# Skip products of the chunked scan grouped ahead of the head products, in a hybrid decoder step on eight cores

## The chip, the cores and the metric

The kernel runs on all 8 NeuronCores of one Trainium2 chip, the same program on each. A core has its own TensorE (PE; weight loads are shown apart as PEld), VectorE (DVE), ScalarE (ACT), GpSimd (POOL) and SyncE (SP, which issues DMAs). Each core works on one prompt sequence of 2048 positions and on 16 of the 128 short sample sequences. The metric is device microseconds of the slowest core.

## The reference, cut to what matters

One decoder layer: a combined input projection feeds three branches, whose outputs are concatenated and projected back. The change lies in the second branch, a Mamba-2 mixer with 16 heads of 64 channels in 2 groups, computed in chunks of 128 positions:

```python
cb = jnp.einsum('bclgn,bcsgn->bclsg', cm, bm)
y_diag = jnp.einsum('bclsg,bclsgk,bcsgkp->bclgkp', cb, decay, xdt)
...
y_off = jnp.einsum('bclgn,bcgkpn,bclgk->bclgkp', cm, h_prev, jnp.exp(acum))
y = (y_diag + y_off).reshape(bsz, t, SSM_HEADS, SSM_HEAD_DIM)
...
y = y + d_skip.astype(f32)[:, None] * xs.astype(f32)
```

So the output of a chunk is a sum of three parts: what the chunk's own positions give (y_diag), what the state from earlier chunks gives (y_off), and the skip, the input times one factor for each head.

## The kernel before, in words

The scan runs over 32 steps on each core: 16 chunks for each of the two groups of 8 heads. A step is split into parts that stand in a hand-written order between other work of TensorE. `front(n+1)` transposes the inputs of the next step and computes its decay exponents (lines 835 to 841), `state(n)` makes the new state (L860), `lift(n+1)` adds to the exponents what a second exponential needs (L853, L854), and `out(n)` computes the chunk's output (L871, L875, L876). ScalarE copies and exponentiates what these leave in PSUM (L1943, L1945, L1949), VectorE multiplies and adds (L1451, L1455, L1462, L1463, L1473, L1476), and in the end gates the output of `out(n)` with L1484.

`out(n)` writes one PSUM bank of 128 rows (two heads of 64 channels) by 4 quarters of 128 positions. A quarter c holds heads 2c and 2c+1, in the lower and upper 64 rows. Each quarter takes one skip product with a full diagonal weight tile of 128 columns (L871), and for each of its two heads one product of the chunk's own part (L875) and one of the state's part (L876). Weight tiles of these are 64 columns wide, so each of them fills only a half of the rows. All products stream 128 columns. There are 20 products in one `out`.

The order of the parts is set by two functions. `third_phase()` runs steps 0 to 15, each with one to three pieces of projection work (blocks of 8 products, L750 or L887) between the parts. `fourth_phase()` runs steps 16 to 31 among the four heads of memory attention (L926, L935, L943), the gate and query projections (L750) and the group norms (L951). The third phase lies in the profile at 227 to 335 us, the fourth at 335 to 605 us. PSUM bank 4 is shared by `front` and `state`: `state(n)` waits until L1451 and L1943 have read what `front(n+1)` left there. Bank 7 belongs to `out` alone. [...]

Of the kernel before, what the change touches and what calls it, by code (L numbers as in the profile page):

```python
# [85 lines left out]
def build(table):  # L86
# [36 lines left out]
    mixT = mix[:, :].rearrange("p (c t) -> p c t", c=24)  # L123
# [7 lines left out]
    def alloc(n, dt=F32):  # L131

        off = top[0]
        top[0] += n * (4 if dt == F32 else 2)
        assert top[0] <= ARENA, top[0]
        return view(off, n, dt)
# [8 lines left out]
    diagD = alloc(8 * 128, BF16).rearrange("p (c t) -> p c t", c=8)  # L145
# [12 lines left out]
    Gd = [alloc(1024, BF16) for i in range(2)]; eR = [alloc(1024, BF16) for i in range(2)]  # L158
    xsbm = [alloc(640, BF16) for i in range(2)]; xdtE = [alloc(512, BF16) for i in range(2)]
# [8 lines left out]
    def bank(b, n=1):  # L168
        return pp[:, b * 512:(b + n) * 512]
# [118 lines left out]
    def wpair(kind, n, k):  # L288

        s = slot_of[(kind, 2 * n)]  # L290
        return ring[:, s * 2048:(s + 2) * 2048].rearrange("p (s k c) -> p s k c", s=2, k=8)[:, :, k, :]
# [399 lines left out]
    def tensor_program(eng):  # L691
        pe = Waiter(eng)
        e = eng

        def take(ring_, key, *freed_by, n=1):
            b, before = ps.take(ring_, key, *freed_by, n=n)
            for ev in before:
                pe.wait_ge(*ev)
            return b
# [162 lines left out]
        def out(n):  # L862
            g, i = n // 16, n % 16
            t0 = i * 128
            b = take((7,), ("yT", n), (D, ("ssd", n, "gated")))
            pe.wait_ge(*D.at("ssd", n, "cTe"))
            pe.wait_ge(*A.at("ssd", n, "hTb"))
            pe.wait_ge(*D.at("setup", "diagD"))
            for c in range(4):
                o = bank(b)[:, c * 128:(c + 1) * 128]  # L870
                e.matmul(o, diagD[:, g * 4 + c, :], mixT[:, g * 4 + c, t0:t0 + 128], start=c == 0, stop=True, skip_group_check=True)  # L871
                for hh in range(2):
                    h = 2 * c + hh
                    oh = o[hh * 64:(hh + 1) * 64, :]
                    e.matmul(oh, xsbm[n % 2][:, h * 64:(h + 1) * 64], Gd[n % 2][:, h * 128:(h + 1) * 128], start=False, stop=True, skip_group_check=True)  # L875
                    ins = e.matmul(oh, hTb[n % 2][:, h * 64:(h + 1) * 64], eR[n % 2][:, h * 128:(h + 1) * 128], start=False, stop=True, skip_group_check=True)  # L876
            ins.then_inc(*P.mark("ssd", n, "yT"))

        def memory_rows(kind, n, mt):
# [23 lines left out]
        for it in third_phase():  # L903
            if it[0] == "front":
                front(it[1] + 1)
            elif it[0] == "state":
                state(it[1])
                lift(it[1] + 1)
            elif it[0] == "out":
                out(it[1])  # L910
            elif it[0] in ("mk", "mv"):
                memory_rows(*it)
            elif it[0] == "kT":
                keys_to_columns(it[1])
            else:
                project(*it)
# [37 lines left out]
        for it in fourth_phase():  # L954
            if it[0] == "front":
                if it[1] < 31:
                    front(it[1] + 1)
            elif it[0] == "state":
                state(it[1])
                if it[1] < 31:  # L960
                    lift(it[1] + 1)
            elif it[0] == "out":
                out(it[1])
            elif it[0] == "scores":
                scores(*it[1:])
            elif it[0] == "turn":
                turn(*it[1:])
            elif it[0] == "attend":
                attend(*it[1:])
            elif it[0] in ("square", "gated", "exp"):  # L970
                pass
            elif it[0] == "mean":
                mean_squares(*it[1:])
            elif it[0] == "mg" and it[2] < 4:
                project(*it)
            else:
                project(*it, banks=HIGH)


        for g in range(2):  # L980
            pe.wait_ge(*D.at("ssd", 15 + 16 * g, "hT"))
            b = take(SEVEN, ("final", g), (A, ("ssd", "final", g)))
            for a in range(4):
                ins = e.transpose(bank(b)[:, a * 128:(a + 1) * 128], hT[:, g * 512 + a * 128:g * 512 + (a + 1) * 128], ident_f[:, :])
# [26 lines left out]
        for k, i in enumerate(V_TILES):  # L1011
            L = width(i)
            for half in range(2):
                b = take(SEVEN, ("v", i, half), (A, ("v", i, half)))
                pe.wait_ge(*loaded("v", 2 * half))
                pe.wait_ge(*loaded("v", 2 * half + 1))
                for kk in range(8):
                    ins = e.matmul(bank(b)[:L], hnT[:, kk, i * 128:i * 128 + L], wpair("v", half, kk), start=kk == 0, stop=kk == 7)  # L1018
# [215 lines left out]
        for it in last_phase():  # L1234
# [22 lines left out]
            elif it[0] == "snorm":  # L1257
                for g in range(2):
                    b = take((4, 5), ("ms", g, 4), (A, ("ynorm", g, 4, "ln")))
                    pe.wait_ge(*A.at("ynorm", g, 4, "sq"))  # L1260
                    for c in range(4):
                        ins = e.matmul(bank(b)[:, 0:64], ones_b[:, :], h0b[:, g * 256 + c * 64:g * 256 + (c + 1) * 64], start=c == 0, stop=c == 3)
# [985 lines left out]
```

## Time and profile before

| what | us |
|---|---|
| median of 3 runs | 1073.32 |
| lowest and highest run | 1068.18, 1074.28 |
| span of the profiled execution, slowest core (core 2) | 1061.6 |
| spans of the 8 cores | 1049.3 to 1061.6 |
| TensorE busy in the span | 913.4 |
| VectorE busy | 569.6 |
| ScalarE busy | 565.6 |

The span runs from the first to the last instruction of a core, and is the only time that the profile gives of its execution. A run's time has some microseconds more around it: the median lies 11.7 us above the profiled span, the lowest run 6.6 us. Busy times of engines overlap each other.

### The profile page before, as it was taken

What the parts mean: (1) busy time and instruction counts of PE and PEld (TensorE: products, weight loads), DVE (VectorE), ACT (ScalarE), POOL (GpSimd) and SP (SyncE); (2) the same over time, 40 slices, a digit from 0 to 9 for tenths busy, and PEclk for the clock granted to TensorE, in tenths of its full rate; (3) what the DMA queues carried; (4) which work ended last, traced back from release to release, by engine and by line L of the source; (5) the groups of instructions that cost most, each with busy time, mean ns of one, the idle gap of its engine ahead of it and who ended that gap; (6) DMA issues with size and microseconds to landing.
All of it is one profiled execution on the core that took longest, in us unless ns stands there. A gap on an engine that the chain in (4) does not pass through costs nothing.

```text
span 1061.6 us, 18660 instructions; the slowest of 8 cores (1049.3 to 1061.6 us)
## 1 busy us (share of the span) xinstructions
PE 913.4 (86%) x6587; PEld 485.8 (46%) x6696; DVE 569.6 (54%) x968; ACT 565.6 (53%) x902; POOL 153.8 (14%) x184
## 2 busy tenths in 40 slices
PE   3589988989998688887786699999998899999987
PEld 2244454456554244444343344455555345545533
DVE  3798995246664354445457676553354353353342
ACT  4576767376666666757667443455557132322320
POOL 2200001001002000000000023311023023333310
PEclk9999999989998699999878699999999899999999
DMA  9941108239311010303000001695379939999941
GB/s 208 219 75 50 42 2 100 33 51 157 53 21 21 1 20 1 41 1 40 1 10 11 24 18 23 93 151 83 61 103 169 207 103 223 244 222 243 248 139 50
DMA packets 101575, 94.52 MB, mean 89 GB/s; under 512 B 6114, under 2 KB 83714, under 8 KB 101484
## 3 DMA queue, kind: packets, MB, share of 16 engines
q0 software_dynamic: 54832, 43.10, 31.3%
q1 hardware_dynamic: 46652, 50.22, 15.7%
q8 instruction: 56, 0.92, 0.4%
q14 instruction: 35, 0.29, 0.1%
HBM read 116.16 MB, written 20.24 MB: 128 GB/s over the span
## 4 chain that ended last, share of the span: by engine, by line
PE 60%; ACT 11%; DMA 11%; issue 8%; DVE 8%; SPq 0%; POOL 0%; DVEq 0%; ACTq 0%; POOLq 0%
PE pp L750 27%; PE pp L1136 10%; PE pp L1018 5%; DMA ring<-w_in 3%; DMA o_ssm_s<-ar 2%; ACT ar L1999 2%; PE pp L875 2%; DMA ar<-c_utri_s 2%; DMA ar<-st_ssm 2%; PE pp L871 1%; PE pp L1044 1%; DVE mix L1334 1%; PE pp L853 1%; PE pp L943 1%; PE pp L854 1%
## 5 line engine op out<-in xcount | busy, mean ns | idle before, releaser
L750 PE MATMUL pp<-hn,ring 128*128 128x512 bf16 (+1 forms) x1703 | 350.3, 355 | 24.8 <-DMA ring<-w_in 9.4
L750 PEld LDWEIGHTS pp<-hn,ring 128*128 128x128 bf16 x1760 | 152.5, 99 | 190.7 <-issue 42.9
L1334 DVE SCALAR_TENSOR_TENSOR mix<-pp,ar,mix 128x509 f32<-128x509 f32 (+1 forms) x144 | 97.9, 744 | 22.2 <-ACT mix L1818 21.6
L1136 PE MATMUL pp<-hn,mix 128*128 128x512 bf16 (+1 forms) x413 | 95.2, 379 | 0.4
L592 POOL TENSOR_TENSOR ar<-ar 128x1 f32<-128x1 f32 (+1 forms) x53 | 37.5, 707 | 365.0 <-DVE ar L1682 131.7
L1675 DVE TENSOR_TENSOR ar<-pp,ar 128x512 f32<-128x512 f32 (+1 forms) x34 | 23.2, 691 | 108.6 <-PE pp L1136 108.6
L1136 PE MATMUL pp<-ring,mix 128*128 128x512 bf16 (+1 forms) x281 | 70.2, 392 | 6.5 <-DVE mix L1784 3.6
L585 POOL DMA_DIRECT2D ring<-w_in x27 | 23.9, 889 | 323.3 <-PE pp L750 289.8
L1136 PEld LDWEIGHTS pp<-hn,mix 128*128 128x128 bf16 (+1 forms) x420 | 41.5, 99 | 49.5 <-issue 0.7
L1018 PE MATMUL pp<-ring,hn 128*128 128x512 bf16 (+1 forms) x272 | 60.9, 383 | 0.5 <-ACT mix L2021 0.5
L1818 ACT ACTIVATE mix<-pp,ar 128x509 f32<-128x509 f32 (+1 forms) x48 | 37.4, 779 | 40.3 <-PE pp L750 39.9
L1949 ACT ACTIVATE ar<-pp 128x1024 bf16<-128x1024 f32 x32 | 32.8, 1026 | 36.5 <-PE pp L854 36.3
L2100 ACT ACTIVATE hn<-ar 128x1024 bf16<-128x1024 f32 (+1 forms) x17 | 18.0, 1057 | 62.8 <-DVE ar L1675 62.5
L853 PE MATMUL pp<-ar 96*128 96x512 bf16 x64 | 27.3, 427 | 25.2 <-ACT ar L1945 15.3
L750 PE MATMUL pp<-hn,mix 128*128 128x512 bf16 (+1 forms) x220 | 46.0, 360 | 0.4 <-issue 0.2
L1136 PEld LDWEIGHTS pp<-ring,mix 128*128 128x128 bf16 (+1 forms) x300 | 29.0, 101 | 36.7 <-issue 9.5
L1018 PEld LDWEIGHTS pp<-ring,hn 128*128 128x128 bf16 (+1 forms) x272 | 26.7, 100 | 33.9 <-issue 4.0
L2062 ACT ACTIVATE ar<-pp 128x512 f32<-128x512 f32 (+1 forms) x34 | 20.1, 598 | 39.6 <-PE pp L1018 38.4
L1862 ACT ACTIVATE mix<-pp 128x512 bf16<-128x512 f32 (+1 forms) x40 | 20.3, 524 | 33.3 <-PE pp L750 33.3
L1622 DVE TENSOR_TENSOR ar<-ar 128x512 bf16<-128x512 bf16 (+1 forms) x40 | 15.1, 379 | 39.9 <-ACT ar L1884 38.8
L1462 DVE TENSOR_TENSOR ar<-ar 128x1024 bf16<-128x1024 bf16 x32 | 22.1, 690 | 26.7 <-ACT ar L1949 26.7
L1529 DVE SCALAR_TENSOR_TENSOR mix<-mix,ar 128x512 bf16<-128x512 bf16 x32 | 21.9, 748 | 24.8 <-ACT ar L2023 20.6
(307 smaller groups left out, 1657.8 us busy)
## 6 DMA issues: line engine op xcount, KB each, us to landing
ring<-w_in POOLq DMA_DIRECT2D x27, 512.0 KB, 11.0
ar<-x_p SPq DMA_DIRECT2D x20, 512.0 KB, 8.3
ar<-ck POOLq DMA_DIRECT2D x16, 512.0 KB, 6.1
ar<-cv POOLq DMA_DIRECT2D x16, 512.0 KB, 8.9
y_p<-ar SPq DMA_DIRECT2D x16, 512.0 KB, 6.5
mix<-x_p SPq DMA_DIRECT2D x12, 512.0 KB, 7.6
ar<-st_ssm SPq DMA_DIRECT2D x22, 256.0 KB, 7.9
o_ssm_s<-ar SPq DMA_DIRECT2D x22, 256.0 KB, 6.8
```

The costliest lines, as they stand in the source:

```text
L585: e.dma_start(out=wview(kind, n), in_=w_src(kind, n).rearrange("(k p) c -> p k c", p=128)).then_inc(*W.mark(stage, kind, n))
L592: e.tensor_tensor(st[:L, col + 2:col + 3], st[:L, col + 1:col + 2], half_c[:L, :], ALU.pow).then_inc(*(G.mark("v", i) if stage == "v" else ...
L750: ins = e.matmul(bank(b)[:, 0:n], w[:, k, (c % 2) * 128:(c % 2) * 128 + 128], hnT[:, k, lo:lo + n], start=k == 0, stop=k == 7)
L853: e.matmul(o, Tr[0:96, t0:t0 + 128], sel3[0:96, 16 + g * 8 + half * 4:20 + g * 8 + half * 4].unsqueeze(2).to_broadcast([96, 4, 128]), star ...
L1018: ins = e.matmul(bank(b)[:L], hnT[:, kk, i * 128:i * 128 + L], wpair("v", half, kk), start=kk == 0, stop=kk == 7)
L1136: ins = e.matmul(bank(b)[:L], mixT[:, k, i * 128:i * 128 + L], wout(k, half), start=k == 0, stop=k == 23)
L1334: e.scalar_tensor_tensor(to, row[:, 0:509 + kk] if q == 0 else row[:, kk:kk + 509], cwc[:, c, 1 + kk:2 + kk], to, ALU.mult, ALU.add).then_ ...
L1462: e.tensor_tensor(head3(Gd[n % 2]), head3(Gd[n % 2]), cbm[:, :].unsqueeze(1).to_broadcast([128, 8, 128]), ALU.mult).then_inc(*D.mark("ssd" ...
L1529: ins = e.scalar_tensor_tensor(y, y, cols[:, 4 * g + c:4 * g + c + 1], RS[g][:, 0:n], ALU.mult, ALU.mult)
L1675: e.tensor_tensor(x[:L, half * 512:(half + 1) * 512], bank(ps.of("out", i, half))[:L], x[:L, half * 512:(half + 1) * 512], ALU.add).then_i ...
L1818: e.activation(acc[u % 5][:, 0:given(q)[1]], bank(b)[:, 0:512] if q == 0 else bank(b)[:, 3:512], AF.Identity, bias=cwc[:, c, 0:1], scale=c ...
L1949: e.activation(Gd[n % 2][:, :], bank(ps.of("R", n), 2), AF.Exp).then_inc(*A.mark("ssd", n, "G"))
```

## The change

The skip products of the four quarters are issued first, all four in turn. Then come the sixteen products with half-width weights, quarter by quarter; within a quarter both heads' products of the chunk's own part, then both heads' of the state's part. Operands, sizes, PSUM addresses, waits and the semaphore are as before.

```diff
+            y = bank(b)
             for c in range(4):
-                o = bank(b)[:, c * 128:(c + 1) * 128]
-                e.matmul(o, diagD[:, g * 4 + c, :], mixT[:, g * 4 + c, t0:t0 + 128], start=c == 0, stop=True, skip_group_check=True)
-                for hh in range(2):
-                    h = 2 * c + hh
-                    oh = o[hh * 64:(hh + 1) * 64, :]
-                    e.matmul(oh, xsbm[n % 2][:, h * 64:(h + 1) * 64], Gd[n % 2][:, h * 128:(h + 1) * 128], start=False, stop=True, skip_group_check=True)
-                    ins = e.matmul(oh, hTb[n % 2][:, h * 64:(h + 1) * 64], eR[n % 2][:, h * 128:(h + 1) * 128], start=False, stop=True, skip_group_check=True)
+                e.matmul(y[:, c * 128:(c + 1) * 128], diagD[:, g * 4 + c, :], mixT[:, g * 4 + c, t0:t0 + 128], start=c == 0, stop=True, skip_group_check=True)
+            for c in range(4):
+                for part, of in ((xsbm[n % 2], Gd[n % 2]), (hTb[n % 2], eR[n % 2])):
+                    for h in (2 * c, 2 * c + 1):
+                        hh = h % 2
+                        ins = e.matmul(y[hh * 64:(hh + 1) * 64, c * 128:(c + 1) * 128], part[:, h * 64:(h + 1) * 64], of[:, h * 128:(h + 1) * 128],
+                                       start=False, stop=True, skip_group_check=True)
             ins.then_inc(*P.mark("ssd", n, "yT"))
```

TensorE's instructions at the first `out` of the third phase stood as follows before: the last product of `lift(1)`, the first quarter with its five products, and the skip product of the second quarter (`pp` is PSUM, `ar` an arena in SBUF, `mix` the branch outputs; 64x128 is a product into 64 rows).

```order
L854 MATMUL pp<-ar 128x512
L871 MATMUL pp<-mix,ar 128x128
L875 MATMUL pp<-ar 64x128
L876 MATMUL pp<-ar 64x128
L875 MATMUL pp<-ar 64x128
L876 MATMUL pp<-ar 64x128
L871 MATMUL pp<-mix,ar 128x128
```

In the changed kernel TensorE has at the same place the rows below, up to the products of `front(2)`. All sixteen half-width products now have one line, 876; later lines of the file have moved down by one.

```order
L854 MATMUL pp<-ar 128x512
L871 MATMUL pp<-mix,ar 128x128 x4
L876 MATMUL pp<-ar 64x128 x16
L835 MATMUL pp<-ar,mix 128x128 x4
L836 MATMUL pp<-ar 128x128
```

What moved: three of the four full-width products have gone ahead of the first half-width one, so that a block of 4 and a block of 16 stand where 1 and 4 took turns four times.

The second place is the first `out` of the fourth phase on TensorE. Before, its last quarter and what follows it (a gate projection of 64 columns and `front(18)`) stood so.

```order
L871 MATMUL pp<-mix,ar 128x128
L875 MATMUL pp<-ar 64x128
L876 MATMUL pp<-ar 64x128
L875 MATMUL pp<-ar 64x128
L876 MATMUL pp<-ar 64x128
L750 MATMUL pp<-hn,ring 128x64 x8
L835 MATMUL pp<-ar,mix 128x128 x4
```

In the changed kernel it reads, with the norm's products ahead of it:

```order
L952 MATMUL pp<-ar 128x512 x4
L871 MATMUL pp<-mix,ar 128x128 x4
L876 MATMUL pp<-ar 64x128 x16
L750 MATMUL pp<-hn,ring 128x64 x8
L835 MATMUL pp<-ar,mix 128x128 x4
```

Here too only the order inside `out` is new; what stands ahead of it and behind it is the same. Nothing moves on another engine, and no instruction is added or removed.

## Rows read from the trace of the kernel before

**Rows 1.** The profile's page: span, TensorE's busy time, granted clock in 40 slices.

```profile
span 1061.6 us, 18660 instructions; the slowest of 8 cores (1049.3 to 1061.6 us)
...
PE 913.4 (86%) x6587; PEld 485.8 (46%) x6696; DVE 569.6 (54%) x968; ACT 565.6 (53%) x902; POOL 153.8 (14%) x184
...
PEclk9999999989998699999878699999999899999999
```

**Rows 2.** Busy time by stage: third phase, fourth phase, one `out` of each.

```profile
core 2: us, PE busy (x) PEld busy (x) DVE busy (x) ACT busy (x) POOL busy (x), PEclk, DMA share, GB/s
...
227.00:335.00 108.00, 103.69 (x930) 63.06 (x944) 73.53 (x122) 68.13 (x95) 13.38 (x12) 1.00 0.49 70
335.00:605.00 270.00, 203.34 (x1364) 105.85 (x1386) 139.91 (x212) 179.77 (x314) 5.26 (x6) 0.85 0.10 13
...
341.10:343.44 2.34, 2.34 (x21) 1.06 (x19) 0.00 (x0) 1.97 (x2) 0.00 (x0) 0.50 0.00 0
280.03:281.61 1.58, 1.58 (x22) 0.87 (x20) 0.33 (x2) 1.32 (x2) 0.00 (x0) 1.00 0.00 0
```

**Rows 3.** The chain that ended last, third phase, by line (share of the stretch).

```profile
by line: PE pp L750 30.5%; PE pp L875 8.0%; DMA o_mv<-mix 8.0%; DMA o_mk<-mix 6.8%; PE pp L871 6.0%; PE pp L853 5.5%; PE pp L841 5.3%; PE pp L854 5.1%; PE pp L835 3.7%; PE pp L887 3.2%; issue 2.6%; PE pp L876 2.5%; PE pp L860 2.1%; ACT ar L
```

**Rows 4.** The same chain in the fourth phase.

```profile
by line: PE pp L750 23.1%; issue 11.5%; ACT ar L1999 7.6%; PE pp L943 4.3%; ACT L1874 3.5%; PE pp L875 3.4%; ACT L1945 3.4%; PE pp L926 3.1%; DVE mix L1521 2.7%; PE pp L935 2.7%; PE pp L871 2.6%; ACT ar L2006 2.6%; PE pp L951 2.5%; PE pp L8
```

**Rows 5.** Timeline of TensorE, one `out` of the third phase: start, length, operation.

```profile
280.03 0.22 PE L871 MATMUL pp<-mix,ar 128*128 128x128 bf16 x1
280.18 0.25 PE L875 MATMUL pp<-ar 128*64 128x128 bf16 x2
280.26 0.23 PE L876 MATMUL pp<-ar 128*64 128x128 bf16 x2
280.41 0.23 PE L871 MATMUL pp<-mix,ar 128*128 128x128 bf16 x1
...
281.61 0.40 PE L835 MATMUL pp<-ar,mix 128*128 128x128 bf16 x4
281.84 0.22 PE L836 MATMUL pp<-ar 128*128 128x128 bf16 x1
```

**Rows 6.** Timeline, weight loads and products of line 1170: 64-column weights in turn.

```profile
837.22 0.63 PE L1170 MATMUL pp<-ar 128*64 128x128 bf16 x8
...
L1170 PEld LDWEIGHTS pp<-ar x8: 106/110/110, 837.2 to 837.6; 128*64 128x64 bf16 x8
L1170 PE MATMUL pp<-ar x8: 219/219/243, 837.2 to 837.6; 128*64 128x128 bf16 x8
```

**Rows 7.** The same of line 1190, whose sixteen alternate between the two halves.

```profile
854.39 0.44 PE L1190 MATMUL pp<-ar 96*64 96x64 bf16 x16
...
L1190 PE MATMUL pp<-ar x16: 195/195/217, 854.4 to 854.6; 96*64 96x64 bf16 x16
```

**Rows 8.** Timeline of TensorE, the first `out` of the fourth phase, at the lower clock.

```profile
341.10 0.31 PE L871 MATMUL pp<-mix,ar 128*128 128x128 bf16 x1
341.34 0.32 PE L875 MATMUL pp<-ar 128*64 128x128 bf16 x2
341.45 0.32 PE L876 MATMUL pp<-ar 128*64 128x128 bf16 x2
...
343.19 0.32 PE L876 MATMUL pp<-ar 128*64 128x128 bf16 x2
343.44 0.61 PE L750 MATMUL pp<-hn,ring 128*128 128x64 bf16 x8
343.87 0.61 PE L835 MATMUL pp<-ar,mix 128*128 128x128 bf16 x4
344.27 0.31 PE L836 MATMUL pp<-ar 128*128 128x128 bf16 x1
```

**Rows 9.** Products of L875 by stage: count, busy, mean ns; third phase, then fourth.

```profile
L875 PE MATMUL pp<-ar 128*64 128x128 bf16 x128 | 16.0, 243 | 0.0
...
L875 PE MATMUL pp<-ar 128*64 128x128 bf16 x128 | 17.8, 271 | 0.0
```

**Rows 10.** Timeline of VectorE behind that `out` of the third phase, and TensorE's L860.

```profile
281.48 0.69 DVE L1462 TENSOR_TENSOR ar<-ar 128x1024 bf16<-128x1024 bf16 x1 [1.25 <-ACT ar L1949]
282.09 0.69 DVE L1463 TENSOR_TENSOR ar<-ar 128x1024 bf16<-128x1024 bf16 x1
282.69 0.69 DVE L1484 TENSOR_TENSOR mix<-pp,mix 128x512 bf16<-128x512 f32 x1
283.29 0.28 DVE L1451 CAST ar<-pp 128x128 bf16<-128x128 f32 x1
...
284.13 0.38 PE L860 MATMUL pp<-ar 128*128 128x512 bf16 x1
```

**Rows 11.** Longest waits of TensorE, then of ScalarE, in the fourth phase: us, times, longest.

```profile
PE pp L853 <- ACT ar L1945: 13.6, 5, 3.4
PE pp L926 <- ACT ar L1999: 9.4, 4, 4.0
...
ACT ar L1949 <- PE pp L854: 30.2, 9, 8.3
ACT mix L1862 <- PE pp L750: 27.6, 10, 3.6
```

## Prediction

> **What bounds the kernel now.** I read the page first: TensorE is busy in 86% of the span, far ahead of the next engine, and its granted clock dips in the middle of the span and hardly elsewhere [rows 1]. Busy time is an average over stages, so the two stages in which the changed part runs come next, in the table by stage [rows 2]. [...]
>
> The chain of waits tells how much of `out` lies on the path. In the third phase its three lines hold 6.0 + 8.0 + 2.5 = 16.5% of 108 us, 17.8 us [rows 3]. One `out` takes 1.58 us there, from its first product at 280.03 to the next part at 281.61 [rows 5], the sixteen take 25.3 us, and so 70% of them are on the path. The rest stands beside two stores of the memory keys and values (6.8 and 8.0%), for which ScalarE waits. In the fourth phase two of the lines hold 2.6 + 3.4 = 6.0% [rows 4]; the row ends ahead of the third line, to which I give the same proportion as in the third phase (2.5 to 14.0), and so 7.1% of 270 us, 19.2 us. One product of L875 lasts 243 ns at the full clock [rows 9] and 0.32 us at the lower one [rows 8]; the fourth phase's mean of 271 ns [rows 9] then makes it 6 of 16 steps at the lower clock and 10 at the full. Those take 10 × 1.58 + 6 × 2.34 = 29.8 us (2.34 from 341.10 to 343.44, [rows 8]), and 64% are on the path.
>
> **What the change does to one `out`.** Nothing is added or removed; TensorE has the same 20 products, in another order. So I price the steps between starts. In the timeline of an `out` [rows 5] a skip product starts at 280.03, the first pair of half-width products 0.15 us later, the second pair 0.08 after that, and the next skip product 0.15 to 0.16 behind it: 0.40 us for each quarter, four times. The two products of L875 start together (x2 with a length of 0.25 us, where one lasts 0.243), and so do those of L876, though in the program L876 of the first head stands between. The two halves of the rows are therefore worked on side by side already, and the new order within a quarter buys nothing. What it does buy are the steps between widths. In the products that follow, four full-width ones in turn start 0.23 us / 4 = 0.057 us apart (281.61 to 281.84). So a step from full to half width, or back, costs 0.16 instead of 0.06 us, and an `out` has eight of them: four in, three between quarters, and one to the next part. The change leaves two.
>
> What a pair costs behind another pair, several times in turn, this `out` never shows. The nearest row is L1170: eight products with 64-column weights and 128 streamed columns, 0.63 us in all, the last lasting 0.22, so seven steps in 0.41 us, 0.059 us each [rows 6]. They all stand in one half. L1190 has sixteen that alternate between the halves, with 64 columns: 0.44 us, less 0.195 for the last, is 15 steps of 0.016 us, 0.033 for a pair [rows 7]. So alternation costs nothing, and 128 columns a pair should come at 0.059. The other end is the 0.08 us that a second pair takes today.
>
> The new `out` at the full clock: three steps between skip products, 0.17; to the first pair, 0.16; seven steps between pairs, 0.41; to the next part, 0.16. That is 0.90 us against 1.58, and saves 0.68 us. With 0.08 for every pair it is 0.17 + 0.16 + 0.56 + 0.16 = 1.05 and saves 0.53. At the lower clock [rows 8]: skip products come 0.10 us apart (343.87 to 344.27 for four), the first pair 0.24 behind, pairs 0.11 apart, the next part 0.25 behind the last pair: 0.30 + 0.24 + 0.77 + 0.25 = 1.56 against 2.34, and saves 0.78.
>
> The weight load of a 64-column product takes 110 ns, longer than the step of 0.059 us, and still L1170 keeps that step: its loads lie under the products ahead of them [rows 6], which gives the 0.90. [...]
>
> **The sum.** Third phase: 16 × 0.68 = 10.9 us less work, 70% on the path, 7.6 us. TensorE then meets waits that it now just misses. The tightest that I find is `state`, which must wait for L1451: behind the `out` at 280.03 VectorE goes without a pause through L1462, L1463, L1484 and L1451 until 283.57, and L860 starts at 284.13 [rows 10]. That start would move to 283.45 and be held until 283.57, a loss of 0.12 us; only where no projection work stands between `lift` and `out`, as here and in the first step, is it that close. I take 7.4 us. Fourth phase: 10 × 0.68 + 6 × 0.78 = 11.5 us less work, 64% on the path, 7.4 us. Here TensorE waits for ScalarE and ScalarE for TensorE, in turn (13.6 us for L1945, 9.4 for L1999; the other way 30.2 and 27.6, [rows 11]). An `out` done sooner starts the next `front` and ScalarE's exponentials sooner, unless ScalarE is still busy with the attention; it is busy in two thirds of this stage, but waits for TensorE about as often as it is waited for. I keep two thirds, 4.9 us; that share is a choice, not read from a row. Together 12.3 us.
>
> Made against the profiled execution: 1061.6 − 12.3 = 1049.3 us of span, and with the 11.7 us that the median of the runs lies above that span, 1061 us. What follows the fourth phase runs behind TensorE's progress and moves forward as a whole. A measurement of this kernel can tell about 0.5%, 5.4 us, from no change.
>
> **The rivals.**
> - *The whole saving counts* (0.16). Paths that were beside the chain were so by little, and every `out` pays: 10.9 + 11.5 = 22.4 us, 1051 us. For it speaks that TensorE is busy in 96% of the third phase; against it, that in the fourth it idles in a quarter of the time.
> - *The gain turns into waits* (0.11). The time saved is idle time in front of L853, L926 and L951 in the fourth phase, and half is lost in the third to ScalarE and VectorE; or TensorE, less busy, gets the lower clock more often. Then 3.8 us are left (half of 7.6), 1069.5 us, no change that could be told. The waits of [rows 11] speak for it, the 0.56 us of room at L860 against it.
> - *A pair pays its weight load whatever is ahead of it* (0.03). Then a pair costs 0.16 as behind a skip product, and an `out` 0.17 + 0.16 + 7 × 0.16 + 0.16 = 1.61 us, against 1.58: no change, 1074 us. The 0.08 between pairs today and the 0.059 of L1170 speak against it. [...]
> - *Alternating halves stops the array* (0.04), so that every half-width product pays a step of 0.16 us: 0.17 + 16 × 0.16 + 0.16 = 2.89 us, 1.31 more than now; on the path for about 21 of 32 steps (70% and 64%), 28 us, 1101 us, slower. It decides from a step of about 0.09 us for each single product on: 0.17 + 0.16 + 15 × 0.09 + 0.16 = 1.84, 0.26 more, 5.6 us in all. Against it stands L1190, which alternates at 0.016 us; its products are only 64 columns long.
>
> **How the numbers follow.** The forecast, 1061 us, has 0.66. Its own range is 1055 to 1065. At the upper end pairs take 0.08 us, so that the third phase gives 16 × 0.53 × 0.70 = 5.9 us, and of the fourth's (10 × 0.53 + 6 × 0.78) × 0.64 = 6.4 us only a third is kept: 8 us. At the lower end the whole 15 us of the path count, and half of the 7.4 us that lie beside it. The range that should hold 8 in 10 reaches on to the case in which every `out` counts and to the one in which waits take most: 1051 to 1070. Faster by over 0.5% are the forecast and the first rival, 0.82; within 0.5% the second and the third, 0.14; slower the fourth, 0.04.
>
> **What would show it.** In the timeline of the changed kernel an `out` of the third phase takes 0.90 us from its first skip product to L835; the four skip products stand 0.06 us apart, and the pairs 0.06. If pairs stand 0.08 apart, the saving is 0.53; if 0.16, the third rival holds; if the two products of a pair don't start together, the fourth. TensorE's busy time falls by some 20 us, VectorE's and ScalarE's stay. The third phase, 108 us long, becomes 100 to 101 at a clock of 1.00, with new idle time ahead of L860 and L853; the fourth becomes some 5 us shorter, with more waiting of TensorE for ScalarE. I would be wrong if the clock in the fourth phase fell from 0.85, or if the third phase turned out to be held by the stores of keys and values.

## Result and the profile after

The changed kernel takes 1053.6 us (median of 4 runs, 1051.9 to 1057.85) against 1071.36 us of the kernel before, a ratio of 0.984 (95% interval 0.98 to 0.9881). Run again with five rounds, beside experiments, it comes to 0.987 (0.9851 to 0.989), 13.9 us on the 1067.46 us of before there. The page of the profiled execution answers to [rows 1]; core 5 is now the slowest.

```profile
span 1050.4 us, 18769 instructions; the slowest of 8 cores (1042.7 to 1050.4 us)
...
PE 901.5 (86%) x6696; PEld 480.6 (46%) x6696; DVE 569.2 (54%) x968; ACT 564.4 (54%) x902; POOL 153.2 (15%) x184
```

TensorE's busy time is 12 us less in this row; the other engines' is the same within about 1 us. That fall is understated: 109 matmul records are missing on core 2, which the page of before shows, and none on core 5. On the six cores whose traces are complete (all but 2 and 4) the median falls from 920.9 to 898.9 us, by 22 us. The timeline of TensorE at one `out` of the third phase answers to [rows 5], and that of the first `out` of the fourth phase, at the lower clock, to [rows 8]; the granted clock is 1.00 over the one and 0.50 over the other. Columns are start, length, engine, line, operation.

```profile
237.36 0.39 PE L871 MATMUL pp<-mix,ar 128*128 128x128 bf16 x4
237.68 0.64 PE L876 MATMUL pp<-ar 128*64 128x128 bf16 x16
238.25 0.40 PE L835 MATMUL pp<-ar,mix 128*128 128x128 bf16 x4
...
338.69 0.63 PE L871 MATMUL pp<-mix,ar 128*128 128x128 bf16 x4
339.26 1.06 PE L876 MATMUL pp<-ar 128*64 128x128 bf16 x16
340.25 0.61 PE L750 MATMUL pp<-hn,ring 128*128 128x64 bf16 x8
```

From the first skip product to the next part an `out` now takes 238.25 − 237.36 = 0.89 us, where it took 1.58, and 1.56 us at the lower clock, where it took 2.34. Eight pairs lie in 0.64 us, less 0.22 for the last: seven steps of 0.06. The weight loads of the same `out`, from the timeline of PEld:

```profile
237.25 0.32 PEld L871 LDWEIGHTS pp<-mix,ar 128*128 128x128 bf16 x4
237.68 0.48 PEld L876 LDWEIGHTS pp<-ar 128*64 128x64 bf16 x16
238.25 0.23 PEld L835 LDWEIGHTS pp<-ar,mix 128*128 128x128 bf16 x4
```

The first load of L871 starts at 237.25, 0.11 us ahead of its product at 237.36. The first loads of L876 and of L835 start with their products, at 237.68 and 238.25. So at both changes of width in this `out` the load isn't brought forward under the product before it. That this is what a step between widths loses is read from these records, not tried by itself. The sixteen loads of L876 lie in 0.48 us, under the products.

The table by stage answers to [rows 2]; its stretches run from the first `out` of a phase on this core to that of the next, or to the product behind the last `out`. Columns are as there.

```profile
230.50:338.70 108.20, 98.85 (x950) 61.42 (x949) 73.14 (x121) 72.21 (x102) 13.10 (x12) 0.95 0.48 69
338.70:591.20 252.50, 188.53 (x1381) 101.90 (x1379) 136.78 (x208) 174.54 (x307) 5.25 (x6) 0.89 0.10 13
```

The same stretches of the kernel before, on its slowest core:

```profile
227.54:341.10 113.56, 105.47 (x933) 63.54 (x948) 73.56 (x121) 72.97 (x102) 13.38 (x12) 0.99 0.46 66
341.10:604.94 263.84, 200.97 (x1358) 105.11 (x1380) 139.28 (x211) 174.88 (x307) 5.26 (x6) 0.86 0.11 13
```

On these two cores TensorE has 12.4 us less to do in the fourth phase and idles 64.0 us where it idled 62.9, as if nearly all of it came off the stage. But a missing record counts as idle time, so core 2 makes the idle time of before too long. In the mean of the eight cores (2 and 4 lack the same records before and after), over the phase as the table of the experiments bounds it, busy time falls by 15.1 us (218.1 to 203.0), idle time grows by 6.4 (61.9 to 68.4), and the phase is 8.7 us shorter (280.0 to 271.4). The granted clock on core 5 is 0.89, not lower than the 0.86 of before on core 2; by the clock records of the eight cores 61.8 us of the phase ran at the lower level, a granted clock of 0.50, in the mean, before 74.2. In the third phase core 5 fell to a clock of 0.95 and is, with core 3, the longest of the eight; so stages are compared below by the median of the eight cores. The chain of waits, third phase, which answers to [rows 3]:

```profile
by line: PE pp L750 31.0%; PE pp L888 9.5%; DMA o_mv<-mix 7.5%; PE pp L876 6.3%; PE pp L841 6.2%; PE pp L853 5.8%; PE pp L854 5.7%; PE pp L835 4.4%; PE pp L860 3.3%; issue 3.3%; PE pp L871 2.5%; ACT ar L1950 2.0%; DVE mix L1501 1.9%; DVE ar
```

The lines of `out` hold 6.3 + 2.5 = 8.8% of the third phase, where they held 16.5%. The longest waits in the fourth phase, of TensorE and then of ScalarE (us in all, times, longest), answer to [rows 11]:

```profile
PE pp L860 <- DVE ar L1452: 12.2, 8, 2.8
PE pp L927 <- ACT ar L2000: 9.8, 4, 4.0
PE pp L853 <- ACT ar L1946: 7.3, 5, 1.5
...
ACT mix L1863 <- PE pp L750: 24.8, 10, 4.5
ACT ar L1950 <- PE pp L854: 24.2, 8, 7.6
```

These can't be held against [rows 11] line by line. Core 2's trace lacks 14 of the 32 records of L860, and a wait ahead of a missing record is put down to the next line, L853. On core 0, which has all records, the two waits stood as follows before (first two lines) and after:

```profile
PE pp L860 <- DVE ar L1451: 11.4, 7, 2.8
PE pp L853 <- ACT ar L1945: 7.3, 5, 1.5
...
PE pp L860 <- DVE ar L1452: 11.4, 7, 2.8
PE pp L853 <- ACT ar L1946: 7.3, 5, 1.5
```

So `state`'s wait for VectorE in the fourth phase was there before the change, and neither of the two changed; the 13.6 us that [rows 11] has for L853 are 7.3 here. For ScalarE, the 30.2 us of [rows 11] take in a wait ahead of 341.10; over the stretch compared here core 2 has this before:

```profile
ACT mix L1862 <- PE pp L750: 27.6, 10, 3.6
ACT ar L1949 <- PE pp L854: 25.2, 8, 8.3
```

The wait for L854 is thus about what it was (24.2 for 25.2); the one for L750 fell from 27.6 to 24.8.

### The profile page after: what moved, and what is told of

The parts are those of the page before. It is cut to its first block, busy times and chain, and to the rows that moved or that the text cites. A ratio compares the mean times of both kernels' runs of the same rounds, so it can differ in the third digit from the quotient of the medians.

```text
span 1050.4 us, 18769 instructions; the slowest of 8 cores (1042.7 to 1050.4 us)
## 1 busy us (share of the span) xinstructions
PE 901.5 (86%) x6696; PEld 480.6 (46%) x6696; DVE 569.2 (54%) x968; ACT 564.4 (54%) x902; POOL 153.2 (15%) x184
## 4 chain that ended last, share of the span: by engine, by line
PE 62%; ACT 11%; DMA 9%; DVE 8%; issue 8%; SPq 1%; POOL 0%; DVEq 0%; ACTq 0%; POOLq 0%
PE pp L750 28%; PE pp L1137 12%; PE pp L1019 4%; DMA ring<-w_in 3%; ACT ar L2000 2%; DMA ar<-st_ssm 2%; DMA ar<-c_utri_s 2%; PE pp L888 1%; PE pp L1045 1%; PE pp L876 1%; DVE mix L1335 1%; DMA o_ssm_s<-ar 1%; PE pp L853 1%; PE pp L854 1%; PE pp L944 1%
## 5 line engine op out<-in xcount | busy, mean ns | idle before, releaser
L750 PE MATMUL pp<-hn,ring 128*128 128x512 bf16 (+1 forms) x1760 | 356.7, 355 | 22.0 <-DMA ring<-w_in 10.2
L750 PEld LDWEIGHTS pp<-hn,ring 128*128 128x128 bf16 x1760 | 151.7, 99 | 189.5 <-issue 39.7
L1137 PE MATMUL pp<-ring,mix 128*128 128x512 bf16 (+1 forms) x300 | 73.4, 394 | 5.0 <-DVE mix L1785 3.6
L750 PE MATMUL pp<-hn,mix 128*128 128x512 bf16 (+1 forms) x224 | 46.4, 362 | 0.0
L1686 DVE SCALAR_TENSOR_TENSOR ar<-ar 128x1024 f32<-128x1024 f32 (+1 forms) x17 | 27.9, 1640 | 13.8 <-POOL ar L592 13.8
L1530 DVE SCALAR_TENSOR_TENSOR mix<-mix,ar 128x512 bf16<-128x512 bf16 x32 | 21.9, 746 | 24.8 <-ACT ar L2024 20.8
```

Source lines behind the costliest of these rows:

```text
L750: ins = e.matmul(bank(b)[:, 0:n], w[:, k, (c % 2) * 128:(c % 2) * 128 + 128], hnT[:, k, lo:lo + n], start=k == 0, stop=k == 7)
L1137: ins = e.matmul(bank(b)[:L], mixT[:, k, i * 128:i * 128 + L], wout(k, half), start=k == 0, stop=k == 23)
L1530: ins = e.scalar_tensor_tensor(y, y, cols[:, 4 * g + c:4 * g + c + 1], RS[g][:, 0:n], ALU.mult, ALU.mult)
L1686: e.scalar_tensor_tensor(x[:L, :], x[:L, :], st[:L, c + 2:c + 3], fgain[:L, :], ALU.mult, ALU.mult).then_inc(*D.mark("out", i, "scaled"))
```

## Experiments

The theory: what an `out` saves is changes of width, at about 0.11 us each beyond a step between equal products, eight of them before and two after. The rivals: that it is the pairing of the two heads, or the turn between operands; and, for the stages, that the saving is lost to waits. The code pieces are cuts and show the loops of `out` alone; `skip(c)` is the skip product of a quarter, `head(h, *p)` a half-width product of head h, p the chunk's part or the state's.

**Skips first, heads in turn.** One half of the change.

```diff
+            for c in range(4):
+                skip(c)
+            for h in range(8):
+                for p in parts:
+                    ins = head(h, *p)
```

> The four skip products first, as in the change, but the sixteen half-width products in the order of before (head by head, the chunk's part and then the state's). If the steps between widths are what the change saves, an out of the third phase takes 0.89 us as in the changed kernel, the two products of a pair still start together, and the ratio to before is 0.984. If the new pairing of the heads is what counts, it takes about 1.3 us or more, and the ratio is above 0.99.

```profile
238.32 0.39 PE L873 MATMUL pp<-mix,ar 128*128 128x128 bf16 x4
238.64 0.64 PE L877 MATMUL pp<-ar 128*64 128x128 bf16 x16
239.22 0.40 PE L835 MATMUL pp<-ar,mix 128*128 128x128 bf16 x4
```

An `out` takes 0.89 to 0.90 us (238.32 to 239.22 by rounded starts), as in the changed kernel. The ratio is 0.9895 (0.9854 to 0.9936), whose interval meets both of the changed kernel's. These two orders of the sixteen take the same time.

**Pairs only.** The other half.

```diff
+            for c in range(4):
+                skip(c)
+                for p in parts:
+                    for h in (2 * c, 2 * c + 1):
+                        ins = head(h, *p)
```

> The other half of the change alone: each quarter's skip product ahead of its own four, as before, but within a quarter both heads' products of one part side by side. By the steps between widths an out stays at 1.58 us and the time is that of before (ratio 0.997 to 1.003). By the pairing of the heads an out falls to about 1.2 us and the ratio to 0.99.

```profile
242.49 0.22 PE L873 MATMUL pp<-mix,ar 128*128 128x128 bf16 x1
242.64 0.30 PE L877 MATMUL pp<-ar 128*64 128x128 bf16 x4
242.88 0.23 PE L873 MATMUL pp<-mix,ar 128*128 128x128 bf16 x1
...
244.06 0.34 PE L835 MATMUL pp<-ar,mix 128*128 128x128 bf16 x3
```

1.57 us, and a ratio of 1.0004 (0.9976 to 1.0033). Pairing alone gives nothing.

**Two blocks.** Four changes of width in an `out`, between eight and two.

```diff
+            for c0 in (0, 2):
+                for c in (c0, c0 + 1):
+                    skip(c)
+                for c in (c0, c0 + 1):
+                    for p in parts:
+                        for h in (2 * c, 2 * c + 1):
+                            ins = head(h, *p)
```

> Two blocks: two skip products, eight half-width ones, and that again; half as many changes of width between before and the change (four in an out in place of eight or two). By the steps between widths an out takes 2 x (0.06 + 0.16 + 3 x 0.06 + 0.16) = 1.10 us, a saving of 0.48 of the 0.69, and the ratio is about 0.989. If only the pairing counts, it is as in the changed kernel, 0.89 us and 0.984.

```profile
235.72 0.28 PE L873 MATMUL pp<-mix,ar 128*128 128x128 bf16 x2
235.93 0.41 PE L877 MATMUL pp<-ar 128*64 128x128 bf16 x8
236.27 0.29 PE L873 MATMUL pp<-mix,ar 128*128 128x128 bf16 x2
...
236.84 0.34 PE L835 MATMUL pp<-ar,mix 128*128 128x128 bf16 x3
```

1.12 us and 0.9919 (0.9886 to 0.9952). With 0.89 for two changes and 1.58 for eight, that is 0.115 us a change in each step of the ladder.

**All half width.** The order of before, but one width throughout: each skip product is split into two with 64 weight columns.

```diff
+            for c in range(4):
+                for hh in range(2):
+                    half_skip(c, hh)
+                for h in (2 * c, 2 * c + 1):
+                    for p in parts:
+                        ins = head(h, *p)
```

> The order of before, quarter by quarter, but each skip product split into two of half width (64 of its weight columns each), so that an out has 24 products of one width and no change of width inside. If it is the change of width that costs, pairs follow each other at 0.06 us: an out from its first product to the next part takes 0.08 + 10 x 0.057 + 0.16 = 0.81 us, with 0.16 in place of 0.06 ahead of it, 0.91 in all, near the changed kernel's 0.89, and the ratio is 0.987 to 0.99. If it is the turn between operands (diagonal and input against the scan's tiles) that costs, it stays near 1.58 us and the ratio near 1.

```profile
237.11 0.25 PE L873 MATMUL pp<-mix,ar 128*64 128x128 bf16 x2
237.19 0.28 PE L878 MATMUL pp<-ar 128*64 128x128 bf16 x4
237.30 0.22 PE L873 MATMUL pp<-mix,ar 128*64 128x128 bf16 x2
237.36 0.28 PE L878 MATMUL pp<-ar 128*64 128x128 bf16 x4
...
237.90 0.40 PE L835 MATMUL pp<-ar,mix 128*128 128x128 bf16 x4
```

0.79 us inside. The change of width now stands ahead of it: the product before the first one starts 0.20 us earlier, in the changed kernel 0.11 (237.25 to 237.36), and with that difference it is 0.89 (rounded). The ratio is 0.9892 (0.9867 to 0.9916), though the operands take turns as in the kernel before and there are four products more. This settles that it is the width.

**Halves apart.** The four skip products first (not shown), then all products of the lower 64 rows, then all of the upper.

```diff
+            for hh in range(2):
+                for c in range(4):
+                    for p in parts:
+                        ins = head(2 * c + hh, *p)
```

> Skip products first, then the eight products of the lower 64 rows, then the eight of the upper. Changes of width as in the changed kernel, but neighbours in the program are now in one half. If TensorE works on both halves side by side only for products that stand near each other, the sixteen come one by one: 0.17 + 0.16 + 15 x 0.057 + 0.16 = 1.34 us for an out, a ratio of about 0.994. If it looks far enough ahead, an out stays at 0.89 us and the ratio at 0.984.

```profile
234.22 0.39 PE L873 MATMUL pp<-mix,ar 128*128 128x128 bf16 x4
234.54 0.89 PE L877 MATMUL pp<-ar 128*64 128x128 bf16 x16
235.36 0.40 PE L835 MATMUL pp<-ar,mix 128*128 128x128 bf16 x4
```

1.14 us: neither of the two. The fifteen steps take 0.89 − 0.22 = 0.67 us, where one by one they take 0.86 and in pairs 0.42. That fits an upper half that begins with the fifth of the eight lower products (0.08 + 3 × 0.057 = 0.25, and then 0.42). The single records of core 3 agree: they fall into two series of eight with like steps, the first from 234.537 on and the second from 234.791, 0.006 us after the fifth of the first (234.785). The ratio is 0.9896 (0.986 to 0.9932), somewhat better than the 0.44 us saved in an `out` would give (13.9 us for the changed kernel's 0.69 make 8.9 for 0.44, a ratio of 0.9917), but within its interval.

**The stages alone.** The new order for `n < 16` alone, and for `n >= 16` alone.

> The new order in steps 0 to 15 alone. By the prediction 7.4 us, ratio 0.993; the third phase about 7.5 us shorter (104 us from its first out to the first of the fourth), the fourth as before, 258 to 264 us. If the stores of keys and values or VectorE hold the third phase, under 4 us.

> The new order in steps 16 to 31 alone. By the prediction 4.9 us, ratio 0.9955, two thirds of what the chain of waits holds. The profile of the changed kernel shows the fourth phase 8 us shorter, so if that is this phase's own doing, 8 us and 0.9925; if the fourth phase gains only because it is entered earlier, nothing.

The third phase alone gives 0.9943 (0.9918 to 0.9968), 6.1 us; the fourth alone 0.9936 (0.9916 to 0.9956), 6.8 us; together 12.9 of the 13.9. The table has, for every kernel, the median of the eight cores in its profile: of the time from the first product of `front(0)` to that of `front(16)`, and from there to L984, the product behind the last `out`, both read from the timelines. The `out` is one at the full clock.

| kernel | `out`, us | third phase, us | fourth phase, us | ratio |
|---|---|---|---|---|
| before | 1.58 | 107.7 | 279.6 | |
| pairs only | 1.57 | 107.3 | 278.3 | 1.0004 |
| two blocks | 1.12 | 102.0 | 273.3 | 0.9919 |
| halves apart | 1.14 | 102.7 | 274.1 | 0.9896 |
| skips first, heads in turn | 0.89 | 100.5 | 271.2 | 0.9895 |
| all half width | 0.89 | 101.3 | 271.3 | 0.9892 |
| the change | 0.89 | 100.7 | 271.5 | 0.984 |
| the change, again | 0.89 | 102.5 | 271.7 | 0.987 |
| third phase alone | 0.89 / 1.58 | 99.7 | 280.7 | 0.9943 |
| fourth phase alone | 1.58 / 0.89 | 107.8 | 271.3 | 0.9936 |

Each phase is shorter in its own kernel and only there, so the fourth does not gain by being entered sooner.

**Skips before state.** The four skip products moved to the head of `state`, in front of its wait.

```diff
+        def state(n):
+            g, t0 = n // 16, n % 16 * 128
+            y = bank(take((7,), ("yT", n), (D, ("ssd", n, "gated"))))
...
+            for c in range(4):
+                e.matmul(y[:, c * 128:(c + 1) * 128], diagD[:, g * 4 + c, :], mixT[:, g * 4 + c, t0:t0 + 128], start=c == 0, stop=True, skip_group_check=True)
             pe.wait_ge(*D.at("ssd", n, "xdtE"))
```

> The changed kernel with the four skip products taken out of out and put at the head of state, where TensorE often waits for L1451 and, behind it, for L1945. Changes of width stay two for each step. If those waits cover the 0.23 us of the skips, an out takes 0.66 us and the kernel gains 0.23 us for a third to a half of the 32 steps, 2 to 4 us on the changed kernel (0.2 to 0.4%). If the skips only delay lift, and ScalarE's second exponential with it, nothing or a loss of up to 2 us.

The gain was missed: 0.9924 (0.9898 to 0.995), which is 5.7 us more than the changed kernel beside it. Its phases take 99.9 and 271.1 us, as without the move, so neither the wait that was to cover the skips nor the delay of `lift` shows in them. The extra time of its profile lies behind the scan: 72.0 us from the first product behind the last `out` to the last one of the gMLP's v projection on five of the eight cores, where most cores of the changed kernel beside it have 68.6. Why, these runs don't settle.

**Sample skips first.** The change, and the same regrouping in the sample sequences' part.

```diff
             for c in range(8):
-                o = bank(b)[:, c * 64:(c + 1) * 64]
-                e.matmul(o, diagD[:, c, :], xact_s[:, c, :], start=c == 0, stop=True, skip_group_check=True)
+                e.matmul(bank(b)[:, c * 64:(c + 1) * 64], diagD[:, c, :], xact_s[:, c, :], start=c == 0, stop=True, skip_group_check=True)
+            for c in range(8):
+                o = bank(b)[:, c * 64:(c + 1) * 64]
                 for hh in range(2):
```

> The changed kernel, and the same regrouping once more where the sample sequences' outputs are made: eight skip products of 64 columns first, then sixteen of half width. There eight groups take 0.28 us each, 2.25 us; by the steps between widths they should take about 0.21 + 0.13 + 7 x 0.033 + 0.15 = 0.72 us. It runs once, so 1.5 us on the changed kernel's time, a ratio to before of about 0.9855 where the changed kernel has 0.987, less than the runs can tell; the trace can.

```profile
851.95 0.41 PE L1205 MATMUL pp<-ar 128*128 128x64 bf16 x8
852.30 0.44 PE L1210 MATMUL pp<-hn,ar 64*64 64x64 bf16 x16
852.67 0.62 PE L1217 MATMUL pp<-ar 128*128 128x128 bf16 x8
```

852.67 − 851.95 = 0.72 us in place of 2.25, as worked out. In the whole it can't be told: 0.9879 (0.9839 to 0.9919), about the changed kernel's 0.987. No version was measurably faster than the change.

## Why the prediction was right, and where not

- *The steps between widths, and the pairs.* Right. The sum was 0.90 us for an `out` and 1.56 at the lower clock; 0.89 and 1.56 were measured. L1170 and L1190 were good neighbours: pairs follow at 0.06 us, their loads hidden. The runs with one half of the change each, with two blocks and with one width show that the change of width is the cause.
- *The third phase, 7.4 us.* Right in size: 7.0 by the medians of the change (5.2 in the second profile), 6.1 (3.4 to 8.8) in the run of this phase alone. The wait that was named for the loss was the wrong one. L860 waited for VectorE before too, which core 2's trace doesn't show: on core 0 it is 1.8 us in two waits before and 2.1 after. What is new there is idle time ahead of L841 (1.7 us) and L835 (1.0 us).
- *The fourth phase, 4.9 us.* Too small: 8.1 us by the medians, 6.8 (4.7 to 9.0) in the run of this phase alone. The losses were not what was mis-sized. The two discounts together, 64% on the path and "I keep two thirds", took 6.6 of the 11.5 us, and TensorE's idle time grew by 6.4 (6.0 in the second profile); since the two thirds were a choice without a row, that they fit is luck. The mis-sized term is the 11.5 us of work: busy time fell by 15.1 (14.4 in the second profile). The sum prices the steps of `out` at the clock that it had and leaves the clock of everything else as it was.
- *The clock.* The feared fall didn't come; 12.4 us less of the phase ran at the lower level. An estimate: six slow `out`s, each 0.78 us shorter, make 4.7 of that. The other 7.7 us are work that moved to the full clock, and at the 0.89 and 1.56 us of an `out` it takes 0.43 less there, 3.3 us. With the 11.5 that is 14.8, near the 15.1. It takes TensorE as busy throughout, and no run held the clock fixed, so that the clock made up the difference isn't shown.
- *The absolute time.* 12.3 us of gain were forecast and 13.9 measured beside a kernel before on the same chip, 17.8 between the first medians. That 1053.6 lies under the forecast's own range of 1055 to 1065, though inside the wide one, is mostly due to the 11.7 us put around the span. The span was forecast at 1049.3 and is 1050.4 in the profiled execution, and in every execution whose spans are on record the time lies only 1.5 to 1.6 us above the slowest core's span. The profiled execution of before was therefore one of about 1063 us, shorter than the four that were timed (1068.18 to 1074.28), and some 10 of the 11.7 us were the difference between executions. That the span came out within 1.1 us is luck in part, as the fourth phase gave more than its term.
- *The rivals.* A pair's unhidden weight load (0.16 us) and a stop at alternating halves are excluded by the 0.06. What does cost is the change of width, 0.115 us each in the runs with eight, four and two of them (1.58, 1.12 and 0.89 us). The sixteen loads of the changed `out` lie in 0.48 us, under the products.

## What to carry to other kernels

Group products by the width of their weights: each change between 128 and 64 columns cost 0.115 us here on top of the step of 0.057 between equal products, and regrouping was free, as the parts of the sum may come in any order. Products of the two halves started 0.006 us apart here with one product between them in the program; eight places apart an `out` took 1.14 us, where it took 0.89 with the heads in turn. Where two engines wait for each other, look at busy time and idle time apart, and at the time at the lower clock, over all cores: here busy time fell by 15.1 us, where the steps of `out` by themselves were estimated at 11.5. And compare traces of cores with complete records, since a missing record turns into idle time and moves a wait to the next line.

## What the runs showed of the hardware

The trace of before and that of the halves apart have starts that don't follow the program's order. Before, in the first quarter of the `out` at 280.03 on core 2 [rows 5], the two records of L875 start at 280.176 and 280.182 us and the two of L876 at 280.256 and 280.262. The program has the first head's L876 between the two of L875, so the second head's L875 began at least 0.074 us ahead of a product that stands before it. With the halves apart, on core 3, the eight starts from 234.537 to 234.953 and the eight from 234.791 to 235.207 have the same steps (0.080, 0.058, 0.055, 0.055, 0.055, 0.058, 0.055 us). A record names no half; read as lower and upper rows, the second eight began 0.006 us after the fifth of the first (234.785) and ahead of its last three. Other distances were not tried.
